# Projection matmuls of a decoder layer: token pieces of 512, 512 and 8 columns in place of three of 344

## The chip, the cores and the metric

The kernel runs on one core of a Trainium2 chip. The metric is the device time of one execution in microseconds (us). Three runs of the kernel before stand at 3166.7, 3167.9 and 3173.63 us.

## The reference

One layer of a decoder trunk is computed for 1024 prompt tokens and 8 sample tokens. The part that the change touches is the combined projection of the normed tokens:

```python
x = x + 0.5 * swiglu(rmsnorm(x, g_ffn1[l]), w1_gate[l], w1_up[l], w1_down[l])
h = rmsnorm(x, g_mix[l])
q, k, v, qi, ki, wi, u, gates = jnp.split(h @ w_in[l], PROJ_SPLITS, axis=-1)
...
o_a = attend(l, q, k, v, qi, ki, wi).reshape(b, t, D_ATTN)
...
merged = g_a * (o_a @ w_pa[l]) + g_b * (o_b @ w_pb[l])
x = x + merged @ w_out[l]
x = x + 0.5 * swiglu(rmsnorm(x, g_ffn2[l]), w2_gate[l], w2_up[l], w2_down[l])
```

`h` has 1024 channels, and `w_in` gives each token 4420 outputs: q, k and v with 512 each, the index queries qi with 256, the index keys ki with 64 and 4 index weights, the state-space input u with 512, and two gates of 1024.

## The kernel before

Activations are held channel-major: 128 channels on the partitions, the T = 1032 tokens (prompt, then samples) along the free dimension. Everything that runs over the tokens is cut into NCH = 3 pieces of CH = 344 columns, given by `cols(c)`. Matrix products are made of three passes over operands that are split into a high and a low part (fp32r): high by high, high by low and low by high (`PASSES`).

The program is one stage after another: first SwiGLU, norm, projections, attention, state space, merge, second SwiGLU, final norm. The projections are the stage of the change. They are 35 units of at most 128 output channels each, in the order of `GROUPS`: one of ki (64 keys and 4 weights, so 68 wide), two of qi, four each of q, k, v and u, and sixteen of gates. `each_unit` walks them in the same order on every engine; units of even and odd number use two halves of the buffers (`par`).

For a unit, SyncE loads 128 columns of `w_in` (`proj_sp`), ScalarE makes the high part (`proj_act_split`), GpSimd the low part (`proj_pool_split`), one unit ahead of TensorE. TensorE (`proj_pe`) then runs, for each of the three token pieces, 24 matmuls (eight blocks of 128 input channels by three passes) into one PSUM bank; each matmul brings a weight load of its own. ScalarE (`proj_act`) takes each piece out of PSUM when its 24th matmul has raised the semaphore `mm`; for q and k it does so twice, once to the kept tensor (line 469) and once to `projected` (line 471), for the gates once with a sigmoid.

The 17 units of ki, q, k, v and u are then turned to token-major form: TensorE waits until all three pieces are out of PSUM (semaphore `ev`, in `turn_blocks`), runs eight transposes of 128 tokens (line 593) and one of the 8 samples (line 597), and goes on with the next unit. The units of qi and of the gates have no such step, but after the two of qi come the index scores (line 624).

The first unit, ki, starts while the norm is still being made. The norm (`norm_act`, `norm_pe`, `norm_dve`, `norm_pool`) works in the same three pieces of 344 columns and raises the semaphore `lo` once for each of the eight channel blocks of a piece. The ki unit waits for it piece by piece:

```python
for c in range(NCH):
    if name == "ki":
        pe.wait_ge(s_norm.lo, s_norm.was.lo + KD * (c + 1))
```

VectorE, beside all this, selects the prompt's keys and scores the samples' cached index keys (lines 1054 to 1062). TensorE transposes the outcome at line 1073, in its own order behind the last unit of the projections; the attention comes after that.

Of the kernel before, what the change touches and what calls it, by code (L numbers as in the profile page):

```python
# [19 lines left out]
ACT = mybir.ActivationFunctionType  # L20
AX = mybir.AxisListType

P = 128
D = 1024
KD = D // P
TP, TS = 1024, 8
T = TP + TS
NCH = 3
CH = T // NCH
# [16 lines left out]

def cols(c):
    return slice(c * CH, (c + 1) * CH)

# [359 lines left out]
def run_units(engine, body, after=lambda name: None):  # L411
    for name in each_unit(engine, body):
        after(name)
# [30 lines left out]
def proj_act_split(nc, act, m, s, u, par, width=P):  # L444

    act.wait_ge((s.raw0, s.raw1)[par], 8 * (u - par) + 16)
    if not (isinstance(u, int) and u < 2):
        act.wait_ge(s.mm, NCH * (u - 1))
    src = m.pr[:, par, :].rearrange("p (k n) -> p k n", k=KD)[:, :, :width]
    dst = m.ph[:, par, 0, :].rearrange("p (k n) -> p k n", k=KD)[:, :, :width]  # L450
    nc.scalar.activation(dst, src, ACT.Copy).then_inc(s.hi, 1)  # L451

def proj_act(nc, act, m, s, s_io, o):

    def unit(name, j, par, u):
        width = dict((g[0], g[2]) for g in GROUPS)[name]
        if not (isinstance(u, int) and u == N_UNITS - 1):
            proj_act_split(nc, act, m, s, u + 1, 1 - par)
        out = {"ki": lambda c: m.kiw[:width, cols(c)],  # L460
               "qi": lambda c: m.qiT[:, j, cols(c)]}.get(name, lambda c: m.tmp[:, par, cols(c)])
        if name == "q":
            act.wait_ge(s.score, IDX_HEADS * (NB - 2))
        for c in range(NCH):
            act.wait_ge(s.mm, NCH * u + c + 1)
            src = m.ps[:width, 3 * par + c, :CH]
            if name in ("q", "k"):
                to = m.qT if name == "q" else m.kT
                nc.scalar.activation(to[:, bass.ds(j, 1), cols(c)].rearrange("p a t -> p (a t)"), src, ACT.Copy)
            f = ACT.Sigmoid if name[0] == "g" else ACT.Copy  # L470
            nc.scalar.activation(out(c), src, f).then_inc(s.ev, 1)
        if name in TOKEN_MAJOR:
            turn_out(name, j, par, u)
        if name[0] == "g":
            act.wait_ge(s.ev, NCH * (u + 1))
            g = j if name == "g" else j + 2 * KD - 2
            act.dma_start(o.gates[bass.ds(g * P, P), :], m.tmp[:, par, :]).then_inc(s.gate_out, 16)
            act.wait_ge(s.gate_out, 16 * (g + 1))

    def turn_out(name, j, par, u):  # L480

        width = IDX if name == "ki" else P
        n = u - FIRST[name] + TMAJ_BEFORE[name]
        if name != "ki":
            act.wait_ge(s.dram, 32 * n)
        for half in range(2):
            act.wait_ge(s.tr, 3 * n + half + 1)
            if name == "u":
                dst = m.stage[:].rearrange("p b n -> p (b n)").rearrange("p (g r c) -> p g r c", g=8, r=8)
                dst = dst[:, :, 4 * half:4 * half + 4, :]  # L490
                src = m.ps[:, 6 + half, :].rearrange("p (r g c) -> p g r c", r=4, g=8)
            else:
                dst = m.stage[:, 4 * half:4 * half + 4, :width]
                src = m.ps[:, 6 + half, :].rearrange("p (b n) -> p b n", b=4)[:, :, :width]
            nc.scalar.activation(dst, src, ACT.Copy).then_inc(s.tev, 1)
        act.wait_ge(s.tr, 3 * n + 3)
        nc.scalar.activation(m.stage_s[:, :width], m.ps[:TS, 3 * par, :width], ACT.Copy).then_inc(s.tev, 1)
        act.wait_ge(s.tev, 3 * n + 3)
        tok, smp = o.token_major[name]
        c0 = bass.ds(j * P, width) if name != "ki" else slice(0, IDX)  # L500
        if name == "u":
            act.dma_start(tok[:, bass.ds(j * NB * P, NB * P)],
                          m.stage[:].rearrange("p b n -> p (b n)")).then_inc(s.dram, 16)
        else:
            act.dma_start(tok[:, :, c0], m.stage[:, :, :width]).then_inc(s.dram, 16)
        act.dma_start(smp[:, c0], m.stage_s[:, :width]).then_inc(s.dram, 16)

    def after(name):
        if name == "ki":
            act.wait_ge(s.ev, NCH)  # L510
            act.dma_start(m.ki2[IDX:2 * IDX, :], m.kiw[0:IDX, :]).then_inc(s.ki_copied, 16)
            act.wait_ge(s.wi_T, 1)
            nc.scalar.activation(m.wi[:].rearrange("p b h -> p (b h)"), m.ps[:, 6, :NB * IDX_HEADS],
                                 ACT.Copy, scale=(IDX_HEADS * IDX) ** -0.5).then_inc(s.wi, 1)
            nc.scalar.activation(m.smp_i[:, 2 * P:], m.ps[:TS, 6, 2 * P:2 * P + IDX_HEADS],
                                 ACT.Copy, scale=(IDX_HEADS * IDX) ** -0.5).then_inc(s.wi, 1)
        if name == "k":
            act.wait_ge(s.smp_out, 32)
            act.wait_ge(s_io.x_away, 16)
            for dst, src in ((m.wib, o.wi_s), (m.qib, o.qi_s)):  # L520
                act.dma_start(dst, src.rearrange("(a b) c -> a (b c)", a=1)
                              .to_broadcast([P, dst.shape[1]])).then_inc(s.bcast, 16)
        if name == "qi":
            act.wait_ge(s.smp_T, 1)
            nc.scalar.activation(m.smp_i[:, :2 * P], m.ps[:TS, 7, :2 * P], ACT.Copy).then_inc(s.wi, 1)
            act.wait_ge(s.wi, 3)
            act.dma_start(o.qi_s, m.smp_i[:, :2 * P]).then_inc(s.smp_out, 16)
            act.dma_start(o.wi_s, m.smp_i[:, 2 * P:]).then_inc(s.smp_out, 16)
            for n, (b, h) in enumerate((b, h) for b in range(2, NB) for h in range(IDX_HEADS)):
                w = (b + 1) * P  # L530
                act.wait_ge(s.dots, n + 1)
                if n >= 2:
                    act.wait_ge(s.score, n - 1)
                nc.scalar.activation(m.tmp[:, n % 2, :w],
                                     m.ps[:, 4 + 2 * (n % 2):6 + 2 * (n % 2), :]
                                     .rearrange("p a n -> p (a n)")[:, :w], ACT.Relu).then_inc(s.relu, 1)

    run_units(act, unit, after)
    act.wait_ge(s.dram, 32 * N_TMAJ)
    act.wait_ge(s.smp_out, 32)  # L540
    act.wait_ge(s.gate_out, 16 * 2 * KD)
# [18 lines left out]
def proj_pe(nc, pe, m, s, s_norm):  # L560
    def unit(name, j, par, u):
        width = dict((g[0], g[2]) for g in GROUPS)[name]
        static = isinstance(u, int)
        pe.wait_ge(s.lo, u + 1)
        if not (static and u < 2):
            pe.wait_ge(s.ev, NCH * (u - 1))
        if name == "q":
            pe.wait_ge(s.relu, IDX_HEADS * (NB - 2))
        for c in range(NCH):
            if name == "ki":  # L570
                pe.wait_ge(s_norm.lo, s_norm.was.lo + KD * (c + 1))
            for k in range(KD):
                for n, (a, b) in enumerate(PASSES):
                    mm = nc.tensor.matmul(m.ps[:width, 3 * par + c, :CH],  # L574
                                          m.ph[:, par, a, k * P:k * P + width], m.xn[:, k, b, cols(c)],
                                          start=(k == 0 and n == 0), stop=(k == KD - 1 and n == 2))
            mm.then_inc(s.mm, 1)
        if name in TOKEN_MAJOR:
            turn(name, j, par, u)

    def turn(name, j, par, u):
        width = IDX if name == "ki" else P
        n = u - FIRST[name] + TMAJ_BEFORE[name]
        src = m.kiw[:, :] if name == "ki" else m.tmp[:, par, :]
        turn_blocks(src, name, width, par, u, n)
# [22 lines left out]
    def after(name):  # L608
# [8 lines left out]
        for n, (b, h) in enumerate((b, h) for b in range(2, NB) for h in range(IDX_HEADS)):  # L617
# [9 lines left out]
            mm.then_inc(s.dots, 1)  # L627

    run_units(pe, unit, after)
    smp_pe_rows(nc, pe, m, s)  # L630

# [1650 lines left out]
```

## Time and profile before

| | |
|---|---|
| profiled execution, first to last instruction (its span) | 3174.7 us |
| runs, median (lowest to highest) | 3167.9 us (3166.7 to 3173.63) |
| TensorE busy with matmuls, share of the span | 2761.3 us, 87% |
| mean granted TensorE clock | 0.902 |
| matmuls of the projections, line 574 | 2520, 408.1 us busy |
| first and last start of a matmul of the projections | 883.0 and 1365.3 us |

The profiled execution is one of its own, beside the three runs; its time outside the span is not recorded apart. Its span is 6.8 us over the median of the runs.
### The profile page before, as it was taken

The page shows a single profiled execution, that of the slowest core. Times are in us where ns is not written, and L with a number is a line of the kernel's source. Part 1 is how long each engine was busy: PE and PEld are TensorE (multiplying, and loading weights), DVE is VectorE, ACT ScalarE, POOL GpSimd, SP SyncE. Part 2 cuts the span into 40 slices and gives each one's busy share as a digit, 9 for nine tenths or more (in the row PEclk, how much of TensorE's full clock was granted, in tenths as well). Part 3 has the DMA queues.
Part 4 walks back from the last instruction along what each step waited for, and adds up shares of the span by engine and source line. Part 5 has one row for each costly group of instructions (what it writes and reads, how often), then busy time and mean ns, then how long its engine had stood idle before and what let it go on. Part 6 is the DMA issues. An engine that isn't in the chain of part 4 may idle for free.

```text
span 3174.7 us, 40963 instructions
## 1 busy us (share of the span) xinstructions
PE 2761.3 (87%) x16047; PEld 2514.3 (79%) x16047; DVE 1319.7 (42%) x2743; ACT 688.8 (22%) x1195; POOL 817.9 (26%) x521
## 2 busy tenths in 40 slices
PE   5999999999679999956689845688879999999996
PEld 4999999999658999944444544577869999999995
DVE  2223222222338999958731355133351222222224
ACT  4211111110133333313332410221041111111103
POOL 2522233232231112224300060022143232322210
PEclk8999999999889999976689555598989999999998
DMA  3211111110211322232222011142011111111101
GB/s 93 67 40 41 41 48 60 40 53 13 97 27 54 93 80 93 87 146 80 80 106 80 29 11 16 45 174 80 14 49 58 41 56 52 41 53 40 41 14 54
DMA packets 182798, 189.56 MB, mean 60 GB/s; under 512 B 18524, under 2 KB 164176, under 8 KB 179784
## 3 DMA queue, kind: packets, MB, share of 16 engines
q1 hardware_dynamic: 162632, 133.19, 14.0%
q0 software_dynamic: 2944, 35.65, 3.0%
q10 hardware_dynamic: 17072, 18.51, 1.6%
q8 instruction: 119, 1.95, 0.3%
q14 instruction: 31, 0.25, 0.0%
HBM read 160.10 MB, written 25.78 MB: 59 GB/s over the span
## 4 chain that ended last, share of the span: by engine, by line
PE 54%; DVE 11%; issue 3%; ACT 3%; DMA 1%; POOL 1%; SPq 0%; ACTq 0%; DVEq 0%; POOLq 0%
PE ps L232 15%; PE ps L574 12%; PE ps L248 8%; PE ps L1822 3%; PE ps L1808 3%; PE ps L1205 2%; PE ps L802 2%; DVE k_index_T_high L1122 1%; PE ps L824 1%; DVE new_small L1120 1%; PE ps L1522 1%; DVE probs L848 1%; PE ps L1562 1%; PE ps L1492 1%; PE ps L1520 1%
## 5 line engine op out<-in xcount | busy, mean ns | idle before, releaser
L232 PE MATMUL ps<-normed_split,f_weights_split 128*128 128x344 f32 x6336 | 1016.0, 323 | 26.0 <-issue 13.9
L232 PEld LDWEIGHTS ps<-normed_split,f_weights_split 128*128 128x128 f32 x6336 | 1011.0, 190 | 28.9 <-issue 15.3
L248 PE MATMUL ps<-f_hidden_split,f_down_split 128*128 128x344 f32 x3168 | 505.1, 321 | 11.9 <-issue 11.9
L248 PEld LDWEIGHTS ps<-f_hidden_split,f_down_split 128*128 128x128 f32 x3168 | 502.1, 189 | 12.4 <-issue 12.4
L279 DVE TENSOR_TENSOR f_hidden<-f_silu,ps 128x344 f32<-128x344 f32 x132 | 67.7, 513 | 877.3 <-PE ps L232 868.9
L574 PE MATMUL ps<-normed_split,in_weights_split 128*128 128x344 f32 (+1 forms) x2520 | 408.1, 323 | 14.8 <-POOL normed_split L110 13.6
L574 PEld LDWEIGHTS ps<-normed_split,in_weights_split 128*128 128x128 f32 (+1 forms) x2520 | 399.9, 188 | 19.3 <-POOL normed_split L110 14.3
L289 DVE SCALAR_TENSOR_TENSOR x_T<-ps,x_T 128x344 f32<-128x344 f32 x528 | 272.9, 517 | 232.5 <-PE ps L248 232.4
L196 POOL TENSOR_TENSOR f_hidden_split<-f_hidden,f_hidden_split 128x344 fp32r<-128x344 f32 x132 | 122.7, 930 | 595.4 <-DVE f_hidden_split L282 595.4
L188 POOL TENSOR_TENSOR f_weights_split<-f_weights_raw,f_weights_split 128x1024 fp32r<-128x1024 f32 x88 | 210.3, 2410 | 81.9 <-ACT f_weights_split L150 81.9
L202 POOL TENSOR_TENSOR f_down_split<-f_down_raw,f_down_split 128x1024 fp32r<-128x1024 f32 x44 | 104.2, 2388 | 436.2 <-ACT f_down_split L166 436.2
L159 ACT ACTIVATE f_silu<-ps 128x344 f32<-128x344 f32 x132 | 60.1, 457 | 676.0 <-PE ps L232 676.0
L727 DVE TENSOR_SCALAR_CACHE_REDUCE x_T<-scores,selection_bits 128x896 f32<-128x896 f32 (+2 forms) x201 | 189.2, 943 | 12.3 <-DVE selection_bits L715 10.2
L550 POOL TENSOR_TENSOR in_weights_split<-in_weights_raw,in_weights_split 128x1024 fp32r<-128x1024 f32 (+1 forms) x35 | 86.4, 2468 | 358.7 <-ACT in_weights_split L451 358.7
L166 ACT ACTIVATE f_down_split<-f_down_raw 128x1024 fp32r<-128x1024 f32 x44 | 44.1, 1051 | 518.9 <-PE ps L248 518.9
L802 PE MATMUL ps<-k_T,q_T 64*128 64x512 f32 (+3 forms) x192 | 111.2, 721 | 21.0 <-DMA values<-out_v_prompt 21.0
L1822 PE MATMUL ps<-merged_split,out_weights_split 128*128 128x344 f32 x576 | 99.8, 338 | 29.5 <-issue 21.6
L1822 PEld LDWEIGHTS ps<-merged_split,out_weights_split 128*128 128x128 f32 x576 | 98.8, 204 | 30.5 <-issue 30.5
L813 PE MATMUL ps<-identity,probs 128*128 128x128 f32 x288 | 60.6, 351 | 69.2 <-ACT probs L891 69.0
L824 PEld LDWEIGHTS ps<-probs_T,values 128*64 128x64 f32 x576 | 86.2, 179 | 43.2 <-ACT probs_T L900 22.3
L813 PEld LDWEIGHTS ps<-identity,probs 128*128 128x128 f32 x288 | 40.4, 174 | 87.8 <-ACT probs L891 77.9
L824 PE MATMUL ps<-probs_T,values 128*64 128x128 f32 x576 | 106.7, 349 | 1.6 <-ACT probs_T L900 1.4
(303 smaller groups left out, 2624.7 us busy)
## 6 DMA issues: line engine op xcount, KB each, us to landing
f_weights_raw<-in_w_gate SPq DMA_DIRECT2D x44, 512.0 KB, 3.9
f_weights_raw<-in_w_up SPq DMA_DIRECT2D x44, 512.0 KB, 4.2
f_down_raw<-in_w_down SPq DMA_DIRECT2D x44, 512.0 KB, 3.5
in_weights_raw<-in_w_in SPq DMA_DIRECT2D x34, 512.0 KB, 3.8
gates_T<-projected ACTq DMA_DIRECT2D x16, 516.0 KB, 2.6
gates<-gates_T SPq DMA_DIRECT2D x16, 516.0 KB, 4.5
x_meanwhile<-x_T SPq DMA_DIRECT2D x1, 4128.0 KB, 15.1
x_T<-x_meanwhile SPq DMA_DIRECT2D x1, 4128.0 KB, 17.7
```

The costliest lines, as they stand in the source:

```text
L188: nc.gpsimd.tensor_tensor(m.wh[:, 2 * e + half, 1, :], m.wr[:, half, :], m.wh[:, 2 * e + half, 0, :].bitcast(F32), ALU.subtract).then_inc( ...
L196: nc.gpsimd.tensor_tensor(m.hh[:, slot, 1, cols(c)], m.hf[:, c, :], m.hh[:, slot, 0, cols(c)].bitcast(F32), ALU.subtract).then_inc(s.hlo, 1)
L202: nc.gpsimd.tensor_tensor(m.dh[:, e, 1, :], m.dr[:, e, :], m.dh[:, e, 0, :].bitcast(F32), ALU.subtract).then_inc(s.dlo, 1)
L232: mm = nc.tensor.matmul(m.ps[:, NCH * half + c, :CH], m.wh[:, 2 * e + half, a, k * P:(k + 1) * P], m.xn[:, k, b, cols(c)], start=(k == 0 a ...
L248: mm = nc.tensor.matmul(m.ps[:, 6 + n % 2, :CH], m.dh[:, e, a, o * P:(o + 1) * P], m.hh[:, 2 * par + e, b, cols(c)], start=(e == 0 and t = ...
L289: nc.vector.scalar_tensor_tensor(out=xs, in0=m.ps[:, 6 + n % 2, :CH], scalar=0.5, in1=xs, op0=ALU.mult, op1=ALU.add).then_inc(s.acc, 1)
L574: mm = nc.tensor.matmul(m.ps[:width, 3 * par + c, :CH], m.ph[:, par, a, k * P:k * P + width], m.xn[:, k, b, cols(c)], start=(k == 0 and n ...
L727: last["counts"].append(steps.issued(V.tensor_scalar(work[:, q % 2, :w], tiles[t], limit[:, t:t + 1], 0.0, op, ALU.add, accum_out=out[:, t ...
L802: mm = nc.tensor.matmul(m.ps[:, 2 * (n % 2) + k0 // 512, :k1 - k0], m.qT[lo:lo + HD, h // 2, b * P:(b + 1) * P], m.kT[lo:lo + HD, h // 2, ...
L813: mm = nc.tensor.transpose(m.ps[:, 4 + k // 4, (k % 4) * P:(k % 4 + 1) * P], m.prob[:, n % 2, k * P:(k + 1) * P], m.ident[:])
L824: mm = nc.tensor.matmul(m.ps[lo:lo + HD, 6, :P], m.v[:, k, h * HD:(h + 1) * HD], m.pT[:, n % 2, k * P:(k + 1) * P], start=(k == 0), stop=( ...
L1822: mm = nc.tensor.matmul(m.ps[:, 6 + n % 2, :CH], m.dh[:, e, a, o * P:(o + 1) * P], m.hh[:, (2 * p + e) % 4, b, cols(c)], start=(e == 0 and ...
```

## The change

The projections alone get another division of the tokens: `PROJ_CHUNKS` holds the pieces 0 to 512, 512 to 1024 (the end of the prompt) and 1024 to 1032 (the samples). The other stages, the norm among them, keep 344. Each unit still has three pieces of 24 matmuls. The ki unit now waits for two pieces of the norm before its first piece and for all three before its second.

```diff
--- before.py
+++ after.py
@@ -46,6 +46,13 @@
 
 def cols(c):
     return slice(c * CH, (c + 1) * CH)
+
+
+PROJ_CHUNKS = (slice(0, 512), slice(512, TP), slice(TP, T))
+
+
+def proj_width(c):
+    return PROJ_CHUNKS[c].stop - PROJ_CHUNKS[c].start
 
 
 
@@ -457,16 +464,16 @@
         width = dict((g[0], g[2]) for g in GROUPS)[name]
         if not (isinstance(u, int) and u == N_UNITS - 1):
             proj_act_split(nc, act, m, s, u + 1, 1 - par)
-        out = {"ki": lambda c: m.kiw[:width, cols(c)],
-               "qi": lambda c: m.qiT[:, j, cols(c)]}.get(name, lambda c: m.tmp[:, par, cols(c)])
+        out = {"ki": lambda c: m.kiw[:width, PROJ_CHUNKS[c]],
+               "qi": lambda c: m.qiT[:, j, PROJ_CHUNKS[c]]}.get(name, lambda c: m.tmp[:, par, PROJ_CHUNKS[c]])
         if name == "q":
             act.wait_ge(s.score, IDX_HEADS * (NB - 2))
         for c in range(NCH):
             act.wait_ge(s.mm, NCH * u + c + 1)
-            src = m.ps[:width, 3 * par + c, :CH]
+            src = m.ps[:width, 3 * par + c, :proj_width(c)]
             if name in ("q", "k"):
                 to = m.qT if name == "q" else m.kT
-                nc.scalar.activation(to[:, bass.ds(j, 1), cols(c)].rearrange("p a t -> p (a t)"), src, ACT.Copy)
+                nc.scalar.activation(to[:, bass.ds(j, 1), PROJ_CHUNKS[c]].rearrange("p a t -> p (a t)"), src, ACT.Copy)
             f = ACT.Sigmoid if name[0] == "g" else ACT.Copy
             nc.scalar.activation(out(c), src, f).then_inc(s.ev, 1)
         if name in TOKEN_MAJOR:
@@ -568,11 +575,11 @@
             pe.wait_ge(s.relu, IDX_HEADS * (NB - 2))
         for c in range(NCH):
             if name == "ki":
-                pe.wait_ge(s_norm.lo, s_norm.was.lo + KD * (c + 1))
+                pe.wait_ge(s_norm.lo, s_norm.was.lo + KD * min(c + 2, NCH))
             for k in range(KD):
                 for n, (a, b) in enumerate(PASSES):
-                    mm = nc.tensor.matmul(m.ps[:width, 3 * par + c, :CH],
-                                          m.ph[:, par, a, k * P:k * P + width], m.xn[:, k, b, cols(c)],
+                    mm = nc.tensor.matmul(m.ps[:width, 3 * par + c, :proj_width(c)],
+                                          m.ph[:, par, a, k * P:k * P + width], m.xn[:, k, b, PROJ_CHUNKS[c]],
                                           start=(k == 0 and n == 0), stop=(k == KD - 1 and n == 2))
             mm.then_inc(s.mm, 1)
         if name in TOKEN_MAJOR:
```

TensorE's order at the first unit, `ki` (`ffn_lo` is the norm's semaphore, `mix_lo` says that the weights are split, `mix_ev` that a piece has left PSUM). Before:

```order
L574 MATMUL ps<-normed_split,in_weights_split 68x344 [waits ffn_lo,mix_lo]
L574 MATMUL ps<-normed_split,in_weights_split 68x344 x23
L574 MATMUL ps<-normed_split,in_weights_split 68x344 [waits ffn_lo]
L574 MATMUL ps<-normed_split,in_weights_split 68x344 x23
L574 MATMUL ps<-normed_split,in_weights_split 68x344 [waits ffn_lo]
L574 MATMUL ps<-normed_split,in_weights_split 68x344 x23
L593 MATMUL ps<-identity,k_index_and_weights_T 128x64 [waits mix_ev]
```

And with the change:

```order
L581 MATMUL ps<-normed_split,in_weights_split 68x512 [waits ffn_lo,mix_lo]
L581 MATMUL ps<-normed_split,in_weights_split 68x512 x23
L581 MATMUL ps<-normed_split,in_weights_split 68x512 [waits ffn_lo]
L581 MATMUL ps<-normed_split,in_weights_split 68x512 x23
L581 MATMUL ps<-normed_split,in_weights_split 68x8 [waits ffn_lo]
L581 MATMUL ps<-normed_split,in_weights_split 68x8 x23
L600 MATMUL ps<-identity,k_index_and_weights_T 128x64 [waits mix_ev]
```

The numbers of matmuls and of waits stay; the widths change, and the last 24 matmuls of the unit have 8 columns.

TensorE's order at one of the units of q, inside a loop; `L593` and `L597` are the transposes to token-major form. Before:

```order
L574 MATMUL ps<-normed_split,in_weights_split 128x344 x72
L588 REGISTER_ALU
L590 ISA
L593 MATMUL ps<-identity,projected 128x128 x8
L597 MATMUL ps<-identity,projected 8x128
```

And with the change:

```order
L581 MATMUL ps<-normed_split,in_weights_split 128x512 x48
L581 MATMUL ps<-normed_split,in_weights_split 128x8 x24
L595 REGISTER_ALU
L597 ISA
L600 MATMUL ps<-identity,projected 128x128 x8
L604 MATMUL ps<-identity,projected 8x128
```

The 72 matmuls of a unit are still 72, 48 of them wide and 24 narrow, with the narrow ones right ahead of the wait for the last piece.

## Rows read from the trace of the kernel before

**Rows 1.** The page: the chain that ended last, by line.
```profile
PE ps L232 15%; PE ps L574 12%; PE ps L248 8%; PE ps L1822 3%; PE ps L1808 3%; PE ps L1205 2%; PE ps L802 2%; DVE k_index_T_high L1122 1%; PE ps L824 1%; DVE new_small L1120 1%; PE ps L1522 1%; DVE probs L848 1%; PE ps L1562 1%; PE ps L1492 1%; PE ps L1520 1%
```

**Rows 2.** The chain in order of time, a unit of u (start us, us, what).
```profile
1157.44 11.36 PE ps L574 x72
...
1168.83 0.47 ACT projected L471
1169.29 0.12 issue
1169.41 1.16 PE ps L593 x8
```

**Rows 3.** The chain in order of time, end of a unit of q.
```profile
1008.58 0.09 ACT q_T L469
...
1008.93 0.46 ACT projected L471
...
1009.51 1.09 PE ps L593 x8
```

**Rows 4.** TensorE's timeline, the gate units (start us, us, engine, line, out<-in, count).
```profile
1183.59 181.98 PE L574 MATMUL ps<-normed_split,in_weights_split 128*128 128x344 f32 x1152
1365.42 0.60 PE L1073 MATMUL ps<-identity,x_T 128*8 128x128 f32 x4
```

**Rows 5.** VectorE's timeline, its last step ahead of line 1073.
```profile
1364.54 0.42 DVE L1059 TENSOR_REDUCE x_T<-x_T 128x64 f32<-128x256 f32 x1
```

**Rows 6.** By source: line 574 in 906.4:911.6; line 1562 (ns min/median/max, first and last start).
```profile
L574 PE MATMUL ps<-normed_split,in_weights_split x19: 465/488/556, 906.3 to 911.5; 128*68 128x344 f32 x19
...
L1562 PE MATMUL ps<-y_T,w_glu x96: 452/452/557, 2058.2 to 2085.8; 128*128 128x344 f32 x96
```

**Rows 7.** By source, as rows 6: weight loads of line 574, 1157.6 to 1168.5 us.
```profile
L574 PEld LDWEIGHTS ps<-normed_split,in_weights_split x70: 187/188/191, 1157.4 to 1168.3; 128*128 128x128 f32 x70
```

**Rows 8.** By source: loads of 68 columns, line 574, 884.4 to 887.6 us.
```profile
L574 PEld LDWEIGHTS ps<-normed_split,in_weights_split x16: 137/138/138, 884.3 to 886.7; 128*68 128x68 f32 x16
```

**Rows 9.** By source: loads of line 1213, 1738 to 1740.9 us, for matmuls of one column.
```profile
L1213 PEld LDWEIGHTS ps<-ones,samples_attention x28: 187/187/187, 1737.8 to 1740.8; 8*128 8x128 f32 x28
```

**Rows 10.** TensorE's timeline: other narrow matmuls, lines 602 and 1470.
```profile
914.60 0.65 PE L602 MATMUL ps<-identity,k_index_and_weights_T 4*128 4x4 f32 x8 [0.52 <-ACT token_major_samples L497]
...
1846.00 0.88 PE L1470 MATMUL ps<-identity,x_T 8*16 8x8 f32 x29
```

**Rows 11.** ScalarE's groups by form: 344 columns, and 4 (busy us, mean ns).
```profile
L471 ACT ACTIVATE projected<-ps 128x344 f32<-128x344 f32 x96 | 43.1, 455 | 140.4 <-PE ps L574 140.3
...
L1431 ACT ACTIVATE b_glu_column<-ps 128x4 f32<-128x4 f32 x1 | 0.2, 174 | 0.0
```

**Rows 12.** TensorE's timeline, the last two pieces of the ki unit.
```profile
894.77 5.52 PE L574 MATMUL ps<-normed_split,in_weights_split 128*68 128x344 f32 x24 [7.63 <-POOL normed_split L110]
906.28 6.48 PE L574 MATMUL ps<-normed_split,in_weights_split 128*68 128x344 f32 x24 [5.99 <-POOL normed_split L110]
```

**Rows 13.** Stretches: us, PE busy (records touching it), granted clock, DMA share, GB/s.
```profile
399.82:403.23 3.41, 3.41 (x13) 0.50 0.60 174
403.24:406.60 3.36, 3.36 (x23) 1.00 0.60 203
...
1737.80:1741.20 3.40, 3.40 (x33) 1.00 0.00 0
1741.30:1744.70 3.40, 3.40 (x18) 0.50 0.00 0
```

**Rows 14.** TensorE's timeline: three pauses in dense work (in brackets, us).
```profile
398.92 9.36 PE L232 MATMUL ps<-normed_split,f_weights_split 128*128 128x344 f32 x48 [2.94 <-issue]
...
539.18 6.06 PE L232 MATMUL ps<-normed_split,f_weights_split 128*128 128x344 f32 x27 [2.42 <-issue]
...
93.43 3.87 PE L232 MATMUL ps<-normed_split,f_weights_split 128*128 128x344 f32 x23 [2.15 <-POOL normed_split L110]
```

**Rows 15.** Stretches, as rows 13: behind two of these pauses, and the projections behind ki.
```profile
539.80:543.10 3.30, 3.30 (x13) 0.50 0.48 143
94.00:96.80 2.80, 2.80 (x20) 1.00 0.00 0
918.70:1365.70 447.00, 428.71 (x2667) 1.00 0.25 76
```

## The prediction

> **What bounds the kernel now.** I read the chain of waits by line first: the projections' matmuls (line 574) hold 12% of the span on the path that ended last [rows 1]. Then the chain in order of time, inside that stage: a unit of u is 11.36 us of matmuls without a break, 0.6 us of waiting for the last piece to leave PSUM, and 1.16 us of transposes, all on the path [rows 2]; a unit of q is the same with a longer wait [rows 3]. The sixteen units of gates are one unbroken row of 1152 matmuls in 181.98 us [rows 4], again 11.36 us a unit. So TensorE alone sets the pace of this stage; weight loading from HBM, ScalarE and GpSimd are hidden. Beside it VectorE works on its own; its last step ends at 1364.96 us [rows 5], and TensorE starts the matmuls that take it at 1365.42, as soon as the last unit is through [rows 4]. The two engines arrive within half a microsecond of each other: time that TensorE adds moves everything behind, time that it saves would meet VectorE at once.
>
> **The change, part by part.**
>
> *The wide pieces.* Before, one matmul of 344 columns takes 11.36/72 = 0.158 us from start to start, that is 0.459 ns a column [rows 2], at granted clock 1.00 [rows 15]; 344 columns at 2.4 GHz would be 0.143. No row has a matmul of this kind with 512 columns. Its floor is 512/2.4 = 0.213 us; if the rate stays at 0.459 ns a column, it is 0.235. At clock 0.50 the same matmul takes (911.5 - 906.3)/18 = 0.289 us, very nearly 344/1.2 = 0.287, and a plain f32 one at clock 1.00 takes (2085.8 - 2058.2)/95 = 0.291, twice 0.143 with 0.004 over [rows 6]: where columns pass at half the pace, nearly all of the extra 0.015 is gone. It isn't the weight load either, since with loads of 138 ns in place of 188 [rows 7, 8] the step is still (886.7 - 884.3)/15 = 0.160 [rows 8]. That points to a limit of the column rate, which grows with the width, so I take 0.235: 48 x 0.235 = 11.28 us a unit.
>
> The Trainium skill (TensorE: Matmul & The Clock Gate, Back-to-back issue gap) gives an isolated warm matmul N/2.4 + 2.5 ns. By that 344 columns would take 146 ns, where rows 2 show 158; by it 512 would take 216 ns, and the sum below would be 32 us smaller. The trace stands against it at 344, so I go by the trace.
>
> *The narrow piece.* 24 matmuls of 8 columns follow one another, each with its own load of 128 columns. Eight columns pass in next to nothing, so the load is the step. The nearest row is line 1213, one column behind a load of 128: (1740.8 - 1737.8)/27 = 0.111 us a step at clock 1.00, with loads lasting 187 ns [rows 9], as long as those of line 574 [rows 7]. Below it stand 0.06 for line 602 (0.65 us for 8, less the tail) and 0.025 for line 1470 [rows 10], above it 0.188 if load and load didn't overlap at all [rows 7]. I take 0.111: 24 x 0.111 = 2.66 us. At clock 0.50 it is some 0.21 (16 starts in 3.4 us) [rows 13].
>
> A unit is then 11.28 + 2.66 = 13.94 us against 11.36, **+2.58 us**. For 34 units: **+87.7 us**.
>
> *The ki unit.* Its first piece now waits for the norm's second piece, so it starts at 894.77 instead of 883; stretched from 5.52 by 512/344 it takes 8.2 us and ends at 903.0, before the norm's third piece at 906.28 [rows 12]: no cost. What is queued behind that wait are the unit's own matmuls and nothing else. After 906.28 there are 24 wide and 24 narrow matmuls instead of 24 of 344, which took 6.48 us: 5.6 to 9.6 us and 2.7 to 5.1 us by the clock, so +1.8 to +8.2; I take **+5**.
>
> *The wait ahead of the transposes.* In 17 units TensorE waits for ScalarE to take out the last piece. That piece is now 8 columns: 0.174 us by a 4-column row, against 0.455 [rows 11], so 0.28 less in the nine units of ki, v and u. In q and k two go out in a row; from 1008.58 to 1009.51 are 0.93 us [rows 3], against two of 0.174: about 0.5 less in eight units. Together **-6 us**; the other end is 0.
>
> *At nothing:* ScalarE takes out 512, 512 and 8 columns instead of three of 344, the wide ones under running matmuls and with an idle 140 us to spend in the group [rows 11]; loads of `w_in`, splits and stores are unchanged, and each has a longer unit to hide under.
>
> *The clock.* Through the whole of the projections behind ki the clock is 1.00, for all the pauses of rows 2 and 3 [rows 15]. The narrow piece makes a far longer stretch with almost no columns: 2.66 us in the units of gates and qi, some 3.1 us with the wait behind it in the others. Two pauses of 2.94 and 2.42 us in dense work each ended at clock 0.50, one of 2.15 did not [rows 13 to 15]; and one-column matmuls, issued without a gap, went from clock 1.00 to 0.50 [rows 13]. So I expect falls: in 11 of the 17 units that are turned, in 9 of the other 18. One fall costs 23 - 13 = 10 matmuls of 0.158 in such a stretch [rows 13], 1.6 us. 20 x 1.6 = **+32 us**, between 0 and 35 x 1.6 = 56.
>
> **Sum:** 87.7 + 5 - 6 + 32 = 119 us on the profiled span of 3174.7, so 3294; the median of the runs is 6.8 lower, and there I forecast 3167.9 + 119 = **3287 us**.
>
> **The rivals.**
>
> *The clock holds.* The only row in which narrow matmuls lose the clock is line 1213 [rows 13], whose loads have 8 rows and not 128 [rows 9]; the narrow pieces may keep it at 1.00. Against it: the pauses of 2.94 and 2.42 us [rows 14]. Then the clock term is 0: +87, 3255 us.
>
> *The wide matmul reaches its floor.* If the extra 0.015 belongs to something that longer pieces cover, a wide matmul takes 0.213: 35 x 48 x 0.022 = 37 us less, +82, 3250 us. For it: rows 6 show full-clock matmuls without the extra. Against it: rows 8, which exclude the load as the cause. Both rivals together: +50, 3218 us.
>
> *The loads don't overlap.* A narrow step of 0.188 adds 35 x 24 x 0.077 = 65 us: +184, 3352 us. Rows 9 speak against it.
>
> *Not slower: the narrow loads vanish.* If the loads could run ahead under the wide matmuls, or went as fast as line 1470's, the unit would gain: with 0.213 for the wide, it breaks even at (11.36 - 10.24)/24 = 0.047 us a narrow matmul; at 0.025 it saves 0.5 us, 18 us in all. But VectorE's last step ends only 0.46 us before TensorE takes it up [rows 4, 5], so the stage could end no more than that earlier: 3167 us, no change. Against it: line 1470 loads 16 columns, not 128, and no row with 128 goes under 0.06. The same section of the Trainium skill gives sustained pairs of load and matmul 131 ns at 512 columns and 81 ns at 128, by which a unit would shrink to 48 x 0.131 + 24 x 0.081 = 8.2 us, with VectorE as the bound again; the 158 ns at 344 columns contradict that, and I give it no more than 1 in 100 within this rival.
>
> That the change doesn't do what it says is no case: the order of the instructions has the 48 wide and 24 narrow matmuls in every unit.
>
> **How the numbers follow.** The forecast 0.46, the clock holds 0.20, the floor 0.22, both 0.04, no overlap 0.05, not slower 0.03. The forecast's own range, with 10 to 35 falls, is 3271 to 3311. The range 3222 to 3325 takes in the two rivals near 3250 and the ends of the ki, wait and clock terms, and leaves out the last three cases. About 0.2% (6 us) is what a measurement of this kernel can tell from no change: slower 0.96, same 0.03, faster 0.01.
>
> **What would show it.** The page's groups of the projections: 1680 matmuls of 512 columns and 840 of 8 in place of 2520 of 344. Per unit of gates 11.3 and 2.7 us in the timeline; a narrow step near 0.06 or 0.19 shows the load term wrong, a wide step near 0.213 the rate term. The granted clock in stretches of the gate units: 1.00 throughout makes the clock term 0. The wait ahead of line 593's transposes should fall to 0.3 to 0.4 us. If the stage isn't longer by 80 us or more, the prediction is wrong at its root.

## The result and the profile after

The change takes 3306.4 us in the median of four runs (3298.87 to 3308.2), against 3168.08 us before in the same comparison. That is 138 us slower; 119 were forecast, and 3306 lies inside the range of 3222 to 3325. The quotient of the two medians is 1.0437; the ratio on record, which is not that quotient, is 1.0414, with a 95% interval of 1.0388 to 1.044.

The page of the profile after, its chain by line and the two groups of the projections:

```profile
span 3304.7 us, 40963 instructions
...
PE ps L581 16%; PE ps L239 15%; PE ps L255 8%; PE ps L1829 3%; PE ps L1815 3%; PE ps L1212 2%; PE ps L809 2%; DVE k_index_T_high L1129 1%; PE ps L831 1%; DVE new_small L1127 1%; PE ps L1529 1%; DVE probs L855 1%; PE ps L1569 1%; PE ps L600 1%; PE ps L631 1%
...
L581 PE MATMUL ps<-normed_split,in_weights_split 128*128 128x512 f32 (+2 forms) x2520 | 525.0, 365 | 16.9 <-POOL normed_split L117 15.7
L581 PEld LDWEIGHTS ps<-normed_split,in_weights_split 128*128 128x128 f32 (+1 forms) x2520 | 436.3, 200 | 107.4 <-issue 17.9
```

Line 581 is line 574 of before. The same 2520 matmuls are busy for 525.0 us instead of 408.1, and their share of the chain goes from 12% to 16% [rows 1]. The span grew by 130.0 us. The stage by itself, from the norm's third piece to the start of the matmuls behind the last unit, grew from 459.1 us (906.28 to 1365.42 [rows 4, 12]) to 589.8 (910.96 to 1500.72, below): by 130.6 us. All of the loss is in it. What lies ahead of it was 4.7 us longer than before in this execution, and what lies behind it 5.3 us shorter, but neither comes again: in two later executions of each kernel the norm's third piece is there at 907.5 and 905.0 us before, at 904.1 and 904.6 with the change, and what lies behind the stage takes 1802 to 1805 us in all four. The stage itself takes 458.8 and 457.2 us there before, 589.7 and 587.1 with the change.

TensorE's timeline after the change, at its main points (start us, us, engine, line, out<-in, count, in brackets the idle time ahead); a row that holds both widths carries the name of its first:

```profile
910.96 9.70 PE L581 MATMUL ps<-normed_split,in_weights_split 128*68 128x512 f32 x48 [4.21 <-POOL normed_split L117]
...
922.82 29.39 PE L581 MATMUL ps<-normed_split,in_weights_split 128*128 128x512 f32 x144
952.56 0.38 PE L621 MATMUL ps<-identity,q_index_T 128*8 128x128 f32 x2 [0.36 <-ACT q_index_T L478]
...
991.37 13.97 PE L581 MATMUL ps<-normed_split,in_weights_split 128*128 128x512 f32 x72 [1.21 <-ACT projected L541]
...
1259.29 241.57 PE L581 MATMUL ps<-normed_split,in_weights_split 128*128 128x512 f32 x1152
1500.72 1.01 PE L1080 MATMUL ps<-identity,x_T 128*8 128x128 f32 x4
```

The same points of before, from its timeline:

```profile
940.36 0.38 PE L614 MATMUL ps<-identity,q_index_T 128*8 128x128 f32 x2 [0.64 <-ACT q_index_T L471]
...
969.73 11.58 PE L574 MATMUL ps<-normed_split,in_weights_split 128*128 128x344 f32 x72 [1.21 <-ACT projected L534]
```

From these starts, and from the ki unit's end at 915.20 before, the loss divides as follows:

| part of the stage | before, us | after, us | difference |
|---|---|---|---|
| ki, from the norm's third piece | 8.9 | 11.9 | +2.9 |
| two units of qi | 25.2 | 29.7 | +4.6 |
| index scores | 29.4 | 38.8 | +9.4 |
| sixteen units of q, k, v, u | 213.9 | 267.9 | +54.1 |
| sixteen units of gates | 181.8 | 241.4 | +59.6 |

The index scores are not touched by the change, and yet lose 9.4 us. Why, the stretches show (us, PE busy with the records touching it, granted clock, DMA share, GB/s): index scores, then the units that are turned to token-major form ("turned units"), then gates.

```profile
952.60:991.30 38.70, 34.02 (x82) 0.65 0.00 1
...
991.40:1259.20 267.80, 261.64 (x1295) 0.91 0.22 65
1259.30:1500.60 241.30, 241.30 (x1154) 0.91 0.19 63
```

Before, the clock was 1.00 through all three [rows 15]. A mean of 0.91 over 267.8 us, between levels of 1.00 and 0.50, is some 48 us at 0.50, and over the gates 43 us; in the index scores it is 27 us.

The index scores do not start at 0.50. The two units of qi ahead of them end at 1.00, and so do the first matmuls of the scores; 1.4 us into the stage the clock falls, and it is back 27 us later, before the stage ends:

```profile
927.00:952.20 25.20, 25.20 (x134) 1.00 0.15 42
952.60:953.90 1.30, 0.84 (x6) 1.00 0.00 0
954.00:981.20 27.20, 24.82 (x54) 0.50 0.01 1
981.60:991.30 9.70, 8.06 (x24) 1.00 0.00 0
```

In the turned units the falls come at the end of the narrow piece or behind it, between 0.7 us ahead of the transposes and 1.5 us after their start, and end early in the next unit. Here a unit of k up to its fall, the fall, and the next unit up to its own:

```profile
1093.90:1107.40 13.50, 13.06 (x69) 1.00 0.27 79
1107.70:1110.90 3.20, 3.20 (x13) 0.50 0.00 0
1111.10:1124.50 13.40, 12.97 (x70) 1.00 0.29 79
```

Read in stretches of 0.2 us, the clock falls 15 times in the sixteen turned units, nine times in the sixteen units of gates (three of these falls last twice as long as the others), and once more with the very last matmuls of the gates. A narrow piece does not always bring a fall: for almost seven units of gates in a row there was none.

```profile
1278.40:1373.60 95.20, 95.20 (x498) 1.00 0.23 72
```

The two widths by themselves, at clock 1.00: by source over a stretch of wide matmuls of a gate unit (ns min/median/max, first and last start), and in the timeline the narrow ones at the end of a qi unit:

```profile
L581 PE MATMUL ps<-normed_split,in_weights_split x47: 387/394/477, 1289.4 to 1300.2; 128*128 128x512 f32 x47
```
```profile
949.83 2.37 PE L581 MATMUL ps<-normed_split,in_weights_split 128*128 128x8 f32 x20
```

The wide step is 10.8/46 = 0.235 us, the narrow one, with a tail of some 0.25, (2.37 - 0.25)/19 = 0.112.

### The profile page after: what moved, and what is told of

Read it like the earlier page. It is cut to its first block, busy times and chain, and to the rows that moved or that the text cites. A ratio compares the mean times of both kernels' runs of the same rounds, so it can differ in the third digit from the quotient of the medians.

```text
span 3304.7 us, 40963 instructions
## 1 busy us (share of the span) xinstructions
PE 2899.1 (88%) x16047; PEld 2565.6 (78%) x16047; DVE 1311.4 (40%) x2743; ACT 692.2 (21%) x1195; POOL 818.3 (25%) x521
## 4 chain that ended last, share of the span: by engine, by line
PE 56%; DVE 10%; issue 3%; ACT 2%; DMA 1%; POOL 1%; SPq 0%; ACTq 0%; DVEq 0%; POOLq 0%
PE ps L581 16%; PE ps L239 15%; PE ps L255 8%; PE ps L1829 3%; PE ps L1815 3%; PE ps L1212 2%; PE ps L809 2%; DVE k_index_T_high L1129 1%; PE ps L831 1%; DVE new_small L1127 1%; PE ps L1529 1%; DVE probs L855 1%; PE ps L1569 1%; PE ps L600 1%; PE ps L631 1%
## 5 line engine op out<-in xcount | busy, mean ns | idle before, releaser
L581 PE MATMUL ps<-normed_split,in_weights_split 128*128 128x512 f32 (+2 forms) x2520 | 525.0, 365 | 16.9 <-POOL normed_split L117 15.7
L581 PEld LDWEIGHTS ps<-normed_split,in_weights_split 128*128 128x128 f32 (+1 forms) x2520 | 436.3, 200 | 107.4 <-issue 17.9
L255 PE MATMUL ps<-f_hidden_split,f_down_split 128*128 128x344 f32 x3168 | 505.7, 321 | 11.9 <-issue 11.9
```

The costliest lines, as they stand in the source:

```text
L255: mm = nc.tensor.matmul(m.ps[:, 6 + n % 2, :CH], m.dh[:, e, a, o * P:(o + 1) * P], m.hh[:, 2 * par + e, b, cols(c)], start=(e == 0 and t = ...
L581: mm = nc.tensor.matmul(m.ps[:width, 3 * par + c, :proj_width(c)], m.ph[:, par, a, k * P:k * P + width], m.xn[:, k, b, PROJ_CHUNKS[c]], st ...
```

## The experiments

The first four kernels were made to part the load of the narrow matmuls from the clock, and both from the wide pieces. Ratios are against the kernel before, as on record (they are not quotients of the medians); the edits are against the change, with lines left out at "...".

**Narrow matmuls between the wide ones.**

```diff
-        for c in range(NCH):
+        for c in range(NCH - 1):
...
-                    mm = nc.tensor.matmul(m.ps[:width, 3 * par + c, :proj_width(c)],
+                    done = [nc.tensor.matmul(m.ps[:width, 3 * par + d, :proj_width(d)],
...
+                            for d in ((0,), (1, 2))[c]]
```

> The pieces of the change, but each narrow matmul right behind the wide one of the second piece that has the same weights, so that no unit has a stretch of narrow matmuls alone. Theory (a narrow matmul costs its own weight load of 0.111 us, and the rest of the loss is clock that falls in the narrow stretch): a pair still takes 0.233 + 0.111 = 0.344 us, but the clock stays at 1.00 through the projections and the index scores, which takes some 50 us off; the second piece of 512 now leaves PSUM last, some 0.4 us more in nine units and 1.0 us in eight, 11 us. About 3306 - 50 + 11 = 3267 us, between 3250 and 3280. Rival, the loads can run ahead under the wide matmuls once they alternate: a pair takes 0.24 us, a unit 11.4 us, about 3180 us. Rival, the clock has no part in it: 3306 + 11 = 3317 us or more.

Measured: 3259.73 us (3240.5 to 3262.35), ratio 1.0279 (1.0222 to 1.0337). In its timeline the gates, and the stretches of index scores, turned units and gates:

```profile
1235.81 221.30 PE L581 MATMUL ps<-normed_split,in_weights_split 128*128 128x512 f32 x1152
```
```profile
946.70:975.90 29.20, 24.51 (x82) 1.00 0.00 1
976.00:1235.80 259.80, 241.95 (x1296) 0.99 0.23 67
1235.90:1456.90 221.00, 221.00 (x1153) 1.00 0.21 69
```

The same matmuls, in another order, hold the clock but for two falls in the turned units, and 47 us are gone (38 against the two later executions of the change, at 3298 us). What is left in the gates, 221.30/16 = 13.83 us a unit against 11.37 before [rows 4], is the price of the narrow matmuls at full clock: 2.46 us a unit. The loads did not run ahead: with 48 wide steps of 0.233 us, 2.65 us remain for 24 narrow ones, 0.110 each, with a wide matmul on either side.

**One narrow matmul of the 24.**

```diff
...
+            passes = [(k, n) for k in range(KD) for n in range(len(PASSES))][:1 if c == NCH - 1 else None]
...
```

> Only the first of the 24 narrow matmuls of a unit is run; the other 23 are left out, so the projections of the 8 sample tokens are incomplete. Theory (the narrow stretch is the whole loss, by its loads and by the clock): 35 x 23 x 0.111 = 90 us and some 50 us of clock go, and a unit of 48 x 0.233 + 0.11 = 11.3 us is as long as before; VectorE, which was half a microsecond ahead, lets it be no shorter. 3160 to 3172 us. Rival, the wide matmuls themselves cost more than three of 344 (the rate is not the same, or ScalarE takes out 512 columns too late): clearly above 3180 us.

Measured: 3159.37 us (3140.53 to 3177.45), ratio 0.9982 (0.9951 to 1.0013). The wide pieces cost nothing against three of 344 that the times can tell, and without the narrow piece the kernel stands where it stood. A small gain of the wide pieces couldn't show here: at the end of the stage TensorE now waits 4.46 us for VectorE (4.06 with the next kernel).

```profile
1369.45 1.02 PE L1081 MATMUL ps<-identity,x_T 128*8 128x128 f32 x4 [4.46 <-DVE x_T L1067]
```

**Pieces of 512, 260 and 260.**

```diff
-PROJ_CHUNKS = (slice(0, 512), slice(512, TP), slice(TP, T))
+PROJ_CHUNKS = (slice(0, 512), slice(512, 772), slice(772, T))
```

> Pieces of 512, 260 and 260 columns: as unequal, and with the same waits for the norm as the change, but no piece under the load floor. A line through 0.158 us at 344 and 0.233 at 512 gives 0.0044 + 0.000446 a column, 0.120 us at 260, just over the 0.111 of a load. Theory: a unit is 24 x (0.233 + 0.120 + 0.120) = 11.4 us, the clock stays at 1.00, and the time is that of the kernel before, 3160 to 3180 us. Rival, a division with a piece of 512 is worse in itself, by the norm's wait or PSUM: 3190 us or more.

Measured: 3167.5 us (3146.84 to 3181.77), ratio 0.999 (0.9959 to 1.0021). By source, a piece of 512 and two of 260:

```profile
L581 PE MATMUL ps<-normed_split,in_weights_split x23: 389/394/398, 1303.0 to 1308.1; 128*128 128x512 f32 x23
...
L581 PE MATMUL ps<-normed_split,in_weights_split x46: 278/283/296, 1308.5 to 1314.0; 128*128 128x260 f32 x46
```

The steps are 5.1/22 = 0.232 and 5.5/45 = 0.122 us, 0.47 and 0.45 ns a column against 0.46 at 344: nearly the same. Unequal pieces, and the longer wait for the norm, aren't worse in themselves.

**Pieces of 512, 392 and 128.**

```diff
-PROJ_CHUNKS = (slice(0, 512), slice(512, TP), slice(TP, T))
+PROJ_CHUNKS = (slice(0, 512), slice(512, 904), slice(904, T))
```

> Pieces of 512, 392 and 128 columns. Theory (below some 240 columns a matmul takes its load, 0.111 us, whatever its width; 128 columns in each are enough that the clock stays): a unit is 24 x (0.233 + 0.179 + 0.111) = 12.55 us, 1.2 more than before, 35 x 1.2 = 42 us, less 4 us because a piece of 128 leaves PSUM sooner: about 3205 us, between 3195 and 3220. Rival, the step follows the columns down to 0.062 us at 128: a unit of 11.4 us, 3160 to 3175 us. Rival, the clock falls here too: 3240 us or more.

Measured: 3206.66 us (3203.4 to 3217.01), ratio 1.0141 (1.0091 to 1.0191). The piece of 128 columns by source, and the clock over most of the stage (the first of these rows lists weight loads, one to a matmul):

```profile
L581 PEld LDWEIGHTS ps<-normed_split,in_weights_split x23: 188/192/192, 1309.4 to 1311.9; 128*128 128x128 f32 x23
```
```profile
970.00:1350.00 380.00, 370.60 (x2161) 1.00 0.26 79
```

2.5/22 = 0.114 us for 128 columns, as for 8: the load sets the step, not the columns. The clock held, and the loss is 39 us, where 38 were worked out from the loads alone.

**Pieces in the order 512, 8, 512.**

```diff
-PROJ_CHUNKS = (slice(0, 512), slice(512, TP), slice(TP, T))
+PROJ_CHUNKS = (slice(0, 512), slice(TP, T), slice(512, TP))
```

> The pieces of the change in the order 512, 8, 512, so that the narrow piece no longer stands right ahead of the wait for PSUM, the transposes and the index scores. Theory (a unit loses the clock when the narrow stretch is long, more surely when the wait follows it, and the index scores ran at 0.50 because the narrow piece of the unit ahead of them had taken the clock): the index scores are back at 1.00 and at some 29 us instead of 39; the units of gates still lose the clock in half the cases or more, as with the change; the turned units lose it less often, but wait 0.4 to 1.0 us longer for a piece of 512. Between 3275 and 3305 us, below the change. Rival, the place of the narrow piece doesn't matter: index scores at 0.50 again and a time of 3306 us or more.

Measured: 3298.63 us (3287.78 to 3321.15), ratio 1.0387 (1.0338 to 1.0435). The time is in the expected span, but it is not shown to be below the change's, of which two later executions took 3298 us as well. The reason given for it is not borne out: the index scores lost the clock 2.3 us after their start and were at 0.50 for most of their length.

```profile
949.30:989.40 40.10, 35.40 (x82) 0.62 0.00 1
```

**Twelve of the 24 narrow matmuls.**

```diff
...
+            passes = [(k, n) for k in range(KD) for n in range(len(PASSES))][:12 if c == NCH - 1 else None]
...
```

> Twelve of the 24 narrow matmuls of a unit are run; the other twelve are left out, so the projections of the 8 sample tokens are incomplete. Theory (loads at 0.111 us each, and falls of the clock only where the narrow stretch is long): the stretch is 1.33 us, the clock stays at 1.00, and against the kernel with one narrow matmul there are 35 x 11 x 0.111 = 43 us more: about 3203 us, between 3192 and 3212, well under halfway from 3159 to the change's 3306, which is 3233. Rival, the loss by the clock is in proportion to the narrow matmuls: 3225 us or more.

Measured: 3207.38 us (3205.86 to 3218.51), ratio 1.012 (1.0073 to 1.0167). In the stretches of turned units and gates the clock held, as expected, and the loss by it is not in proportion to the narrow matmuls; but the index scores, the first row, lost the clock again, 1.3 us after their start, which I had not expected.

```profile
937.10:975.90 38.80, 34.09 (x82) 0.65 0.00 0
976.00:1199.00 223.00, 216.84 (x1097) 1.00 0.27 78
1200.00:1399.60 199.60, 199.60 (x960) 1.00 0.24 77
```

**Both kernels twice more**, for the clock of the index scores. The edits are none.

> The kernel before once more, for the granted clock of its index scores, which ran at 0.50 with the change, with the order 512, 8, 512 and with twelve narrow matmuls, and at 1.00 in the other kernels. Theory after the last runs (that stage starts at the edge of losing the clock and it is chance on which side an execution falls): seen over these four executions, the clock of the stage differs between executions of one kernel, about 29 us at 1.00 and 39 us at 0.50. Rival (the narrow pieces take it): the two of before both 1.00, the two of the change both 0.50.

> As the first of these four: a second execution of the kernel before. Chance: either clock. Rival: 1.00 and some 29 us for the index scores.

> As the first of these four, with the change. Chance: either clock in the index scores. Rival: 0.50 and some 39 us. By both, narrow steps of 0.111 us, wide ones of 0.233 us, and falls in nearly every turned unit and in half or more of the sixteen units of gates.

> As the third of these four: a second execution with the change. Chance: either clock in the index scores. Rival: 0.50 and some 39 us.

Measured, one execution each: 3172.85 and 3168.22 us before, 3298.04 and 3297.9 with the change. The index scores of the four, in this order:

```profile
941.30:970.50 29.20, 24.54 (x82) 1.00 0.00 1
```
```profile
937.10:966.30 29.20, 24.54 (x82) 1.00 0.00 1
```
```profile
945.70:984.40 38.70, 34.03 (x82) 0.65 0.00 1
```
```profile
945.30:985.50 40.20, 35.29 (x82) 0.62 0.00 1
```

My theory of chance fell, and its rival held: both of before kept 1.00, both of the change fell to 0.50 for most of the stage. Over all twelve profiled executions the stage lost the clock in the five whose units have twelve or more matmuls of 8 columns in a row, 1.3 to 2.3 us after its start in each, and kept 1.00 in the seven others. The other falls came again as expected: 15 and 14 in the sixteen turned units, nine in the gates of either execution (in one a tenth at their end).

## Why the prediction was right

**The bound.** TensorE alone set the pace, as the chain said: VectorE finished early, and then waited for line 1080, with nothing of the added time hidden.

```profile
1501.77 1.06 DVE L1069 COPY k_index_T_high<-ps 8x512 f32<-8x512 f32 x1 [119.80 <-PE ps L1080]
```

**Wide pieces.** Right: a constant cost per column was forecast, 0.235 us, and 0.232 to 0.235 were measured. The rival of a floor of 0.213 us is not what these rows show. With one narrow matmul a unit, the wide ones alone came out level with before. The Trainium skill (TensorE: Matmul & The Clock Gate, Back-to-back issue gap) gives 216 ns from start to start for an isolated warm matmul of 512 columns; the trace, with 232 to 235, does not agree.

**Narrow piece.** Right: 0.111 us a matmul was forecast from a row with another kind of operand, 0.110 to 0.112 were measured. At 128 columns the step was still 0.114. A unit costs 2.46 us more at full clock where 2.58 were forecast; 34 of them make 84 us of the loss in place of 87.7.

**The ki unit** lost 2.9 us where 5 were taken, between the ends of 1.8 and 8.2. Its narrow matmuls were priced too high, at 2.7 to 5.1 us for 24: its loads have 68 columns [rows 8], and a step was 0.064 us (last section), 1.5 us for 24. The upper end for the wide ones, 9.6 us, was scaled from a row that was at 0.50 for part of its length only; by the 0.289 us of rows 6 it would be 10.3. They took 8.1, from 910.96 to the first narrow one at 919.1.

**The wait ahead of the transposes.** Right in size: at the end of a unit of k and of a unit of u, from the chain in order of time:

```profile
1106.97 0.02 issue
1106.99 0.05 ACTq L476
1107.04 0.05 issue
1107.09 0.09 ACT k_T L476
1107.17 0.17 ACT projected L478
1107.34 0.12 issue
1107.46 1.87 PE ps L600 x8
```
```profile
1226.65 13.75 PE ps L581 x72
1240.40 0.02 issue
1240.42 0.19 ACT projected L478
1240.61 0.12 issue
1240.73 1.97 PE ps L600 x8
```

A unit of k waits about half a microsecond instead of 0.93 [rows 3], one of u 0.33 instead of 0.6 [rows 2], some 6 us in all.

**The clock.** The mechanism was right, in that the narrow stretch brings the falls: broken up between wide matmuls, or halved, it costs the units next to no clock. The term was too small: 32 us were forecast. The interleaved kernel, with the same matmuls and the clock held, is 47 us faster, though a piece of 512 now leaves PSUM last ahead of the transposes. By stretches: the gates lose 241.57 - 221.30 = 20.3 us to it. A turned unit at 1.00 would take 13.75 us and some 1.6 for its wait and transposes, 15.35, against 267.9/16 = 16.74, which is 22 us for sixteen. The index scores lose 9.4. That is some 52 us. (Behind ki the clock of before was not 1.00 from the very start: it stood at 0.50 from 915.2 to 918.6 us, in the first unit of qi, and does so with the change too, for as long, so that nothing of it is in the difference.) The 42 us of the units lie within the term's 0 to 56. What was mis-sized is, first, a place: I counted falls in the units, and did not ask what runs behind the narrow piece. In most units the transposes ran at half pace for all or part of their length (1.87 us for eight in the unit of k above, against 1.16 [rows 2]), and the index scores, which stood in no term, lost the clock soon after their start for 27 us. Second, how many and how long: 11 falls were taken for the 17 turned units, and 15 came in sixteen; nine came in the gates, as taken, but three of them were double. At half pace half the time is lost, so my 32 us stood for 64 us at 0.50, and the turned units and gates alone show 48 + 43 = 91.

The terms as measured, 84 + 3 - 6 + 52 = 133 us, come within 3 us of the stage's 130.6; the rest I can't place. The medians lie further apart, 138 us, since the span of before was 6.6 us over the median of its four runs, and that of the change 1.7 under its own.

## What to carry to other kernels

At full clock a matmul of this kind cost the larger of its columns and its weight load: 0.11 us at 8 and at 128 columns, 0.122 at 260, 0.158 at 344, 0.235 at 512. A remainder of a few columns pays a full load for each of its matmuls, so the division that leaves one was worse than the even one. The two divisions here whose pieces all stay above the load, three of 344 and 512 with two of 260, took the same time (the bound is an estimate from 0.111 us and 0.459 ns a column: some 240 columns for loads of 128). When work is made sparse on TensorE, price the clock too, and price it for what runs behind the sparse stretch, not only inside it; where a narrow piece can't be avoided, its matmuls can be spread between wide ones: here that kept the clock, though it didn't hide the loads.

## What the runs showed of the hardware

The load's part follows its own number of columns. In the ki unit, whose loads have 68 columns, the narrow step was (920.5 - 919.1)/22 = 0.064 us at clock 1.00, little more than half of 0.111:

```profile
L581 PE MATMUL ps<-normed_split,in_weights_split x23: 202/203/203, 919.1 to 920.5; 128*68 128x8 f32 x23
```

Loads did not overlap better next to long matmuls: interleaved, each narrow matmul still added 0.110 us.

The index scores are the open end. They start at 1.00 in every execution. Where they lose the clock, it stays at 0.50 for 27 to 31 us, though TensorE is busy for 24.82 of 27.20 us; where they don't, the same matmuls with much the same pauses hold 1.00 to their end. Why twelve narrow matmuls a unit, which cost the units themselves no clock, or a narrow piece with 24 wide matmuls between it and the scores, bring the fall was not settled. Nor was it settled why, with the change, some units of gates lose the clock and almost seven in a row keep it.
